# A hybrid decoder trunk on one core: the RWKV-7 triangular systems solved at once on VectorE, and the layer-0 recurrence rewritten in turns of two chunks with 64x64 tiles

## The diff under test

Layer 0 is rewritten in two places.

**In project0.** The SiLU gate's tiles move forward to 13 to 20; GLA's low-rank tile is 21 and q, k, v are 22 to 29. For each pair of heads PE forms the 64x64 products of b and a for both heads and all 16 chunks (`bonds`: 32 matmuls of 64x64 weights), DVE masks them (`keep_bonds`) and ACT stores them to DRAM (`store_bonds`, four DMAs of 64-float rows a pair). After the last pair ACT loads all 128 systems back into `GV` as `X`, a system on each partition, and DVE solves them with 62 steps of two tensor_tensors each. ACT holds tile 25 (`keep_qk(3)`, whose place the scratch takes) until the solve ends, stores X to DRAM, and only then starts the decay chain of GLA, which works in `GV`. SP loads the inverses back in rows of 64 floats.

**In chunks0.** Eight turns of two chunks, unrolled. Operands of 64 rows are used where they lie, in 64x64 tiles of the array (row half h or e, column half e or h); no staged copies with zeros. The inverse comes from DRAM (`TT(n)`). `solve` applies it to a and to the mixed values; `transitions` folds a chunk into one matrix for state and output, so that the recurrence proper is `step(n, e)`: S goes through one product, a copy with the decay on DVE, and the next product.

The diff, cut to its core:

```diff
+W0_ORDER = list(range(13)) + list(range(22, 30)) + list(range(13, 22))
...
+            def bonds(p):
+                pe.wait_ge(pair_done, p + 1)
+                if p + 1 < PAIRS:
+                    pe.wait_ge(low_kept, 2 * p + 4)
+                for m in range(TT):
+                    for h, e in ((0, 0), (1, 1), (0, 1), (1, 0)):
+                        hs, es, at = (slice(i, i + C) for i in (h * C, e * C, m * P + e * C))
+                        last = pe.matmul(PS[6 + h][es, m * C:(m + 1) * C], BK[hs, 0, p, at], AR[hs, 0, p, at],
+                                         start=True, stop=True)
+                last.then_inc(ab_done, 1)
...
+                    if j == 1 and p:
+                        bonds(p - 1)
...
-            tile(W0_GLOW, W0_GLOW % 2)
-            tile(W0_GLA, 0)
+            tile(W0_GATE, W0_GATE % 2)
+            bonds(PAIRS - 1)
+            for n in range(W0_GATE + 1, W0_GLA + 1):
+                tile(n, n % 2)
...
+            keep_gate(0)
+            store_bonds(PAIRS - 1)
+            act.wait_ge(ab_out, 64 * PAIRS)
+            act.dma_start(X, bonds_dram.rearrange("n e p h j i -> (n e p h) j i")).then_inc(x_in, 16)
...
+            act.wait_ge(gz_done, GP)
+            for j in range(3):
+                keep_qk(j)
+            act.wait_ge(solved, 2 * (C - 2))
+            keep_qk(3)
+            act.dma_start(solved_dram.rearrange("n e p h j i -> (n e p h) j i"), X).then_inc(solved_out, 16)
+            act.wait_ge(solved_out, 16)
...
+            def solve():
+                dve.wait_ge(x_in, 16)
+                dve.memset(X.rearrange("p j i -> p (j i)")[:, 0:C * C:C + 1], 1.0)
+                for j in range(1, C - 1):
+                    n = C - 1 - j
+                    tmp = TMP[:, 0:j * n].rearrange("p (c i) -> p c i", i=n)
+                    if j > 1:
+                        dve.wait_ge(solved, 2 * (j - 1))
+                    dve.tensor_tensor(tmp, X[:, j:j + 1, j + 1:C].to_broadcast([P, j, n]),
+                                      X[:, 0:j, j:j + 1].to_broadcast([P, j, n]), ALU.mult).then_inc(solved, 1)
+                    dve.wait_ge(solved, 2 * j - 1)
+                    dve.tensor_tensor(X[:, 0:j, j + 1:C], X[:, 0:j, j + 1:C], tmp, ALU.add).then_inc(solved, 1)
...
-            body(0, apply=False)
-            with pe.Fori(1, NC) as c:
-                body(c)
...
+                for p in range(PAIRS):
+                    for h, e in FOUR:
+                        last = pe.matmul(PS[2 + e][half(h), p * P:(p + 1) * P], WU[half(e), p, h, 0, :],
+                                         RB[half(e), p, h].rearrange("p a c -> p (a c)"), start=True, stop=True)
+                last.then_inc(s["pm_done"], 1)
...
+            def value_parts(n):
+                after(pe, "ot_kept", n)
+                after(pe, "s_kept", 2 * n)
...
+                parts4 = [(p, i, h) for p in range(PAIRS) for i in range(2) for h in range(2)]
+                for p, i, h in parts4:
+                    last = to_state(0, p, i, h)
+                    to_output(1, p, i, h)
+                last.then_inc(s["nv_done"], 1)
+                for p, i, h in parts4[:8]:
+                    to_output(0, p, i, h)
+                pe.wait_ge(s["nv_done"], n + 1)
+                for k, (p, i, h) in enumerate(parts4):
+                    last = to_state(1, p, i, h)
+                    if k >= 8:
+                        last = to_output(0, p, i, h)
+                last.then_inc(s["vp_done"], 1)
...
+            for n in range(NP):
+                more = n + 1 < NP
+                if more:
+                    turns_av(n + 1)
+                    keys(n + 1)
+                step(n, 0)
+                gla_keys(n)
+                if more:
+                    turns_bk(n + 1)
+                    bonds(n + 1)
+                step(n, 1)
+                if more:
+                    mixed_values(n + 1)
+                gla_values(n)
+                if more:
+                    solve(n + 1)
+                turn_output(n)
+                if more:
+                    transitions(n + 1)
+                gla_state(n)
+                if more:
+                    value_parts(n + 1)
+                gla_turn(n)
```

More of the change, by code:

```diff
@@ L469, in _ @@
                 last.then_inc(gz_done, 1)
[L471 to L474 removed]
+            for n in range(W0_GLA + 1, W0_TILES):
+                tile(n, n % 2)
         @block.scalar
@@ L549, in _ @@
                 act.activation(z, z, ACT.Exp, scale=1.0 / NORMALIZER).then_inc(g_exp, 1)
-            for j in range(2, 4):
-                keep(W0_GLA + j, QK[:, 1, j % 2, :], ACT.Copy)
             act.wait_ge(g_scaled, 4)
@@ L772, in _ @@
+            for n in range(NP):
+                rows_r(n)
+                bonus(n)
         @block.tensor
         def _(pe):
-            def each(pairs, bank, width, base, products, done):
-                n = len(products(0))
-                for q in pairs:
-                    for i, (lhsT, rhs) in enumerate(products(q)):
-                        last = pe.matmul(PS[bank][:, base + q * width:base + (q + 1) * width], lhsT, rhs,
-                                         start=(i == 0), stop=(i == n - 1))
-                if done:
-                    last.then_inc(s[done], 1)
@@ new lines, in keys, with turns_bk @@
+            def keys(n):
+                after(pe, "pm_kept", n)
+                for p in range(PAIRS):
+                    for h, e in FOUR:
+                        last = pe.matmul(PS[2 + h][half(e), p * P:(p + 1) * P], BK[half(h), 1, p, chunk(n, e)],
+                                         AR[half(h), :, p, chunk(n, e)], start=True, stop=True)
+                last.then_inc(s["r1k"], 1)
+            def turns_bk(n):
+                pe.wait_ge(s["r1v_kept"], n + 1)
+                for a in range(2):
+                    for p in range(PAIRS):
+                        last = pe.transpose(PS[a][:, p * P:(p + 1) * P], BK[:, a, p, tokens(n)], ident[:])
+                last.then_inc(s["r2b"], 1)
@@ new lines, in gla_state @@
+            def gla_state(n):
+                after(pe, "gs_kept", 2 * n + 1 if n + 1 == NP else 2 * n + 2)
+                pe.wait_ge(s["gv_done"], n + 1)
+                for e in range(2):
+                    for q in range(GP):
+                        for h in range(2):
+                            last = pe.matmul(PS[6 + h][half(e), q * P:(q + 1) * P], QK[half(h), 0, q, chunk(n, e)],
+                                             GS[half(h), (2 * n + e) % 3, q, :], start=False, stop=True,
+                                             skip_group_check=True)
+                last.then_inc(s["go_done"], 1)
@@ new lines, in _ @@
+            solve(0)
+            transitions(0)
+            value_parts(0)
+            for n in range(NP):
+                more = n + 1 < NP
[20 more added lines that the diff above has]
+                gla_turn(n)
```

816 lines of the change are left out of this document (418 added, 398 removed).

## The computation

```python
def gla_rwkv_mixer(h, w_in, ...):
    proj = h @ w_in                      # 1024 x 3728
    gq, gk, gv, g_low, rw, gate = split(proj)
    # A: gated linear attention, 4 heads, dk 64, dv 128, chunks of 64
    S = S * decay[chunk] + k_chunk^T v_chunk
    o_a = masked(q k^T) v + q S_prev
    # B: RWKV-7, 8 heads of 64 x 64 state, a token at a time
    for t in range(T):
        sa = S @ a_t                     # a = -kk, b = kk * a
        S = S * w_t + outer(sa, b_t) + outer(v_t, k_t)
        o_b[t] = S @ r_t
    # per-head norms, times silu(gate), one output projection
    return (concat(norm(o_a), norm(o_b)) * silu(gate)) @ w_out
```

## The kernel as it stood

| | us |
|---|---|
| median of 3 executions | 1454.05 |
| their range | 1452.88 to 1454.24 |
| the profiled execution, its span from first to last instruction | 1473.4 |
| project0, first tile to the recurrence's first matmul | 34.0 to 393.7 |
| chunks0, to the first matmul of the output projection | 393.7 to 843.5 |
| output projection, layer 1 and the end | 843.5 to 1473.4 |

### One profiled run, no edit

One profiled execution on the slowest core, in us unless ns is written; L12 is line 12 of the kernel. 1 busy time (PEld: TensorE's weight loads), 2 busy tenths in 40 slices (PEclk: granted clock), 3 DMA queues, 4 the chain that ended last, 5 costly groups with the idle time before them and its releaser, 6 DMA issues. The chain is left out here.

```text
span 1473.4 us, 22512 instructions
## 1 busy us (share of the span) xinstructions
PE 1414.5 (96%) x8360; PEld 1194.1 (81%) x8360; DVE 710.1 (48%) x1475; ACT 413.9 (28%) x960; POOL 370.0 (25%) x401
## 2 busy tenths in 40 slices
PE   4999999999899999999999999989999999999897
PEld 3777787888799999999999844468888878888786
DVE  5488864000256665565565442143552024698333
ACT  6233335110233233233233311130111023355221
POOL 2223323332222122122122000031233252442500
PEclk9999999999899999999999899999999985699999
DMA  4111011121400000100000105111111010002011
GB/s 179 55 43 43 29 58 58 43 85 71 154 21 0 0 0 0 57 0 0 0 0 12 46 0 228 43 54 45 56 43 56 29 44 28 16 29 114 29 43 72
DMA packets 20648, 69.45 MB, mean 47 GB/s; under 512 B 2288, under 2 KB 2944, under 8 KB 20480
## 3 DMA queue, kind: packets, MB, share of 16 engines
q1 hardware_dynamic: 19456, 64.72, 12.4%
q10 hardware_dynamic: 1152, 4.19, 0.7%
HBM read 56.32 MB, written 12.58 MB: 47 GB/s over the span
## 5 line engine op out<-in xcount | busy, mean ns | idle before, releaser
L1227 PE MATMUL ps<-HNH,WH 128*128 128x512 f32 x896 | 354.9, 396 | 6.5 <-DVE WL L1292 3.5
L1227 PE MATMUL ps<-HNL,WH 128*128 128x512 f32 x896 | 350.6, 391 | 0.0
L1227 PE MATMUL ps<-HNH,WL 128*128 128x512 f32 x896 | 350.5, 391 | 0.0
L1227 PEld LDWEIGHTS ps<-HNH,WH 128*128 128x128 f32 x896 | 169.6, 189 | 44.8 <-issue 9.9
L1227 PEld LDWEIGHTS ps<-HNH,WL 128*128 128x128 f32 x896 | 169.8, 189 | 37.2 <-issue 1.9
L1227 PEld LDWEIGHTS ps<-HNL,WH 128*128 128x128 f32 x896 | 169.4, 189 | 35.5
L1126 PE MATMUL ps<-BK,SG 128*128 128x512 f32 x256 | 113.6, 605 | 1.4 <-PEq L710 1.4
L1126 PEld LDWEIGHTS ps<-BK,SG 128*128 128x128 f32 x256 | 49.6, 194 | 64.3 <-issue 64.3
L1015 ACT ACTIVATE XT<-ps 128x512 f32<-128x512 f32 x80 | 47.8, 597 | 189.2 <-PE ps L779 188.9
L1588 ACT ACTIVATE GV<-GV,nm 128x256 f32<-128x256 f32 x128 | 64.0, 501 | 91.6 <-DVE nm L1609 91.3
L1548 PE MATMUL ps<-V,GV 128*128 (+1 forms) x512 | 79.5, 309 | 0.5 <-DVE GV L1622 0.4
(11 more groups left out here) (275 smaller groups left out, 2519.6 us busy)
## 6 DMA issues: line engine op xcount, KB each, us to landing
GV<-in_w1t SPq DMA_DIRECT2D x18, 512.0 KB, 3.3
AR<-in_x SPq DMA_DIRECT2D x16, 512.0 KB, 7.0
WA<-in_w0t SPq DMA_DIRECT2D x16, 512.0 KB, 3.2
RAW<-in_w0t SPq DMA_DIRECT2D x8, 512.0 KB, 3.3
gate_dram<-RAW ACTq DMA_DIRECT2D x8, 512.0 KB, 2.6
SG<-gate_dram SPq DMA_DIRECT2D x1, 4096.0 KB, 14.3
BK<-in_wout SPq DMA_DIRECT2D x4, 1024.0 KB, 5.6
h_dram<-H SPq DMA_DIRECT2D x8, 512.0 KB, 2.6
```

The costliest lines, as they stand in the source:

```text
L1227: last = pe.matmul(out, a, b, start=(k == 0 and i == 0), stop=(k == n - 1 and i == 2))
```

## Forecast, written ahead of the run

PE, busy 96% of the span, was taken as the bound. Recurrence start at 462 plus 244 us gave 706 at the output projection against 843.5, 137.5 us less in span; 1454 - 136 = 1318 us, range 1240 to 1430.

## Measured

The edit saved 14.3% of the run time.

The changed kernel takes **1243.44 us** at the median of 4 runs (1239.74 to 1252.05), the kernel before 1454.05 beside it; the ratio is 0.857, 95% interval 0.8515 to 0.8629. A second comparison gave 0.857 again (0.8503 to 0.8642). Runs over 1.5% above the fastest of the same kernel (of the kernel before, those from 1479.94 us on) are left out of every ratio, median and range from here on, while a profiled execution is read by its stages whatever its total. The change is faster by 211 us, where 136 was forecast: the sign came, and so did the mechanism, but for one of its terms. The recurrence makes up most of what was missed. The time lies only 3 us above the lower end of the forecast's range, 1240, nearer to the rival of four tiles at once (1260, given a chance of 0.15) than to the forecast itself (1318).

The account below looks back on a forecast made before the run.

Parts of the forecast that it names:

- the rival of four tiles at once: Small matmuls: column halves overlap as well and the clock holds; recurrence 185 us, time 1260 us; chance 0.15.
- The bound and the mechanism: Whole kernel: PE bounds it, so time goes only where PE gets less to do or has to wait.
- The rivals that end slower: Recurrence: lower clock throughout, 1487 us, chance 0.09; or small records at 0.107 each without overlap, 1514 us, chance 0.05.
- Term 1, price of a record: Recurrence: a small record costs 0.107 us with 128 moving columns and 0.055 with 64.
- Term 1, overlap: Recurrence: row halves of the array run side by side, column halves do not; PE's work is 22.5 us a turn.
- Term 1, one bank for both row halves: Recurrence: row tiles barred from one PSUM bank would add 2.6 us a turn, 22 in all; left to the range.
- Term 1, waits: Recurrence: `value_parts` waits 2.5 us for ACT and `turn_output` about 1.1 for DVE, together 3.6 a turn.
- Term 1, clock: Recurrence: 45 us of the loop run at 1.2 GHz, which costs 20 us.
- Term 2: project0: PE's added small matmuls, masks, stores and load of X; last masks end at 220.5, DVE begins the solve at 235.
- Term 3: Solve on DVE: 111 us undisturbed, 155 with POOL blocking 3.5 us per tile; ends at 391, PE idles 29 before tile 27.
- Term 4: After the solve: store, decay chain to 432, PE idle 30 us before tile 28; recurrence starts at 462, 68 later.
- The second idle stretch: End of project0: PE idles 30 us before tile 28, which waits for tile 26's bank.

Follow-up runs that it names:

- the last run of experiment 2: The changed kernel with small products ordered so two column halves of the same rows alternate in the keys (row halves in the transitions); 1262.68 us.
- Experiments 4 and 6: 4: the change with ACT keeping the output before GLA's root, 1218.94 us; 6: that plus tiles 28/29 in other banks and DVE's normalise before GLA's states, 1191.74 us.
- experiment 1: The changed kernel with POOL's splits of weight tiles 15 to 29 cut to 8 columns of one block; 1223.98 us.
- all three edits: The changed kernel with tiles 28/29 in other PSUM banks, ACT's output kept before GLA's root, DVE's normalise before GLA's states; 1198.17 us, ratio 0.825.

## Looking back

### Why the prediction was right, and where it was off

**The bound and the mechanism: right.** The time went where PE got less to do. The rivals that end slower needed a turn of 44.6 us or more; it is 21.3.

**Term 1, price of a record: right.** Records with 128 moving columns step at 0.109 us in their corner, those with 64 at about half, as the timeline of PE shows for `mixed_values`, which goes to two corners (29 of its 32 records):

```profile
538.53 1.08 PE L879 MATMUL ps<-VV,AKM 64*64 64x64 f32 x29
```

1.08 less the 0.22 of the last is 0.86 us for 29 records, or 0.06 for each pair.

**Term 1, overlap: wrong, and it is the step that failed.** "Column halves of the same rows do not" run side by side was a choice between two readings that no row of before could tell apart, and it went the wrong way. The starts of the transitions above (four within 0.02 us) and the keys of the last run of experiment 2 show all four corners at work at once. The turn is 4.8 us shorter than forecast, 41 of the 60 us by which the recurrence was over-estimated. Without its waits of 3.2 us it is 18.1, where 22.5 was forecast and 17.9 by the rival; the rival's whole recurrence, 185 us, stands against 183.7 measured. That this comes so close is in part luck, since the rival had nothing at the lower clock and the loop lost some 6 us to it (by the estimate under the clock below). The rule of the Trainium skill ("TensorEngine Tiling (Array Packing)", Key Properties), that 64x64 mode is four tiles in parallel, is borne out by the same rows.

**Term 1, one bank for both row halves: rightly left out of the sum.** The inverses of L892 write both row halves to one bank and still take 1.70 us for 32 records, where 31 steps of 0.109 would be 3.4. Their two corners start 0.068 and 0.041 us apart, so these rows alone would leave room for very short turns at the bank; in `mixed_values`, above, which also writes both row halves to one bank, the records start in pairs 0.006 us apart, a pair each 0.058. Gotcha 1 of the same page of the Trainium skill, by which row tiles can't access one bank simultaneously, is not seen here: the 22 us that the forecast put on it are not there.

**Term 1, waits: right.** Forecast 3.6 us a turn; 14.4 + 9.3 us over the loop are 3.2 for each of 7.5 turns. Experiments 4 and 6 show both by taking them away, each by moving one call on the engine that was waited for.

**Term 1, clock: wrong in size.** 45 us at 1.2 GHz were assumed, worth 20 us; the loop had 12.9, with the granted clock at 0.96. The assumption rested on attention, where PE is busy and the clock falls; the loop's gaps did not make it worse. Two turns with 3.4 us each at the lower clock take 22.8 us instead of 21.3, so the 12.9 us cost some 6 by an estimate, 14 less than forecast: most of the other 19 us of the error.

**Term 2: right in its sum, with luck.** The last masks end at 218.1 (forecast 220.5), and the solve begins at 236.1 (235). Between them the stores and their issue took the 7 us that were forecast, but the load of X, issued at 225.2, took 10.9 instead of 7.2; the masks, 2.4 early, covered most of that.

**Term 3: right in kind, off by a fifth in one price.** Undisturbed 111 us, forecast and measured. POOL's block was forecast as the whole 3.5 us of its work on each tile; VectorE loses 2.8, since one instruction of its own completes within each of POOL's stretches (1.88 us of work in the 4.7 above). So 144.5 instead of 155, the end at 380.6 instead of 391, and the idle stretch 18.7 instead of 29. The rule of the Trainium skill ("SBUF — State Buffer", Who interferes with whom) that VectorE's operations with two SBUF inputs contend with GpSimd's reads of SBUF agrees with experiment 1. Two points of the forecast's reading of it do not hold here. It is not VectorE alone that waits: POOL's two operations take 4.6 us instead of 3.6. And it is not exactly the operations with two SBUF inputs that are held: a copy of 16 elements with one of them (L641) takes 2.13 us at 398.64, beside POOL's subtraction, and 0.18 with POOL idle. Operations with an input from PSUM are not held: COS<-ps,es (L1789) takes 0.68 us in all 16 cases, six of them beside POOL.

**Term 4: right.** The store took 6.3 us (forecast 7.2), the decay chain ended at 419.9 instead of 432, 10 of these 12 inherited from term 3; and ACT issued the store ahead of its copy of tile 25's second half, not behind. The second idle stretch is 25.8 (30). SP's loads of the inverses cost nothing, as forecast: none is among PE's waits. The recurrence starts at 448.0 instead of 462.

**The sum.** In spans, 86 us lie between the forecast gain of 137.5 and the measured 223.6: 60 are the recurrence, 14 its start and 13 attention's clock in these two executions, with 1 back in between. The last of these no term foresaw, and it went the change's way by chance. At the median 75 are left (136 against 211), since the profiled execution of before was longer than its median.

### What to carry to other kernels

When small tiles take the place of a full one, count the records and how many corners of the array can work at once; put neighbours in the instruction order on different corners, and take the slot (the step of some 0.11 us in which every corner can start a record), not the record, as the unit of cost. When a stage shrinks by more than half, list its waits anew: two of them, 3.2 us together, are 15% of a turn of 21, and moving two calls on the engines that were waited for took most of them away. And when long VectorE work is put beside tiles that POOL prepares, count a loss for VectorE with each of POOL's instructions: here 2.8 us for the two that prepare a tile, of the 4.6 that these take.

### What the runs showed of the hardware that was not expected

- **Order of corners matters less than the overlap.** Corner after corner costs 2.30 us for 32 records, not 3.38: records of the next corner begin while the last ones of the previous are outstanding.
- **A granted clock that differs between executions of the same work.** Attention, with 1,160 records and PE busy for 98% of it, spent 3.4 us at 1.2 GHz in two profiled executions (134.5 and 134.4 us long), 27.3 in two (143.2), 41.0 in four (149.8), 71.7 in three, that of the kernel before among them (162.8 to 163.1), and 102.4 in one (176.3): some 0.42 us for each microsecond at the lower level. The stages ahead of it were of every kind. What decides it no run here tells. It is the largest disturbance of the comparison, 42 us from end to end, nearly as large as the gain of all three edits, so these kernels are compared by stage.
- **A block that is paid for by both.** In the rows of the solve above, while VectorE and POOL collide, VectorE's two operations take 4.7 us instead of 1.9 and POOL's two 4.6, where the earlier trace rows had 3.6.
